# Work beside the weights put ahead of the splits in ScalarE's and VectorE's batches, with other banks for four groups and other orders at the ends of stages

## The chip, the cores and the metric

One core of one Trainium2 chip runs the program. The time is device microseconds of that core, the median of three executions. The profile is of one further execution.

## The reference

Two transformer blocks in float32 on 256 tokens of width 2048, batch 1, depth 1. Cut to what matters:

```python
# first block
h = rms_norm(x, g_mix_pre); proj = h @ w_in               # attention, recurrence, gates
merged = sigmoid(gate_a) * (y_attn @ w_attn_branch) + sigmoid(gate_b) * (y_hgrn @ w_hgrn_branch)
x = x + rms_norm(merged @ w_out, g_mix_post)
gate, up = split(rms_norm(x, g_ffn_pre) @ w_gate_up)
x = x + rms_norm((silu(gate) * up) @ w_down, g_ffn_post)
x = x + rms_norm((p @ w_ple_proj) * sigmoid(rms_norm(x, g_ple_pre) @ w_ple_gate), g_ple_post)
# second block
proj = rmsnorm(x, norm1) @ w_in_2                         # indexed sparse attention, forgetting attention
x = x + mix @ w_o_2
u = rmsnorm(x, norm2) @ w_up_2                            # then a causal convolution of width 3
x = x + (silu(gate) * val) @ w_down_2
out = rmsnorm(x, final_g)
```

## The kernel before, in words

**Weights and splits.** All weights are read once, as a stream of 128x128 tiles, four tiles to a *batch* (also called a tick), two batches to a *unit* of 512 KB that SyncE fetches into one of four buffers `raw`. Each batch has a number; there are 1804. Matmuls run on float32r operands, and full accuracy comes from splitting each operand into a high part, which is the value rounded by a cast, and a low part, the rest. ScalarE makes the high part of a batch (`half`, L1074, `hi<-raw`), VectorE the low part (`low_half`, L1618, `lo<-raw,hi`). The activations are split once, into `XS` and `HS`. TensorE multiplies high by high and low, then low by high (L612, helper `mm`). There are six buffers for split batches (`SPL`), and both engines split five batches ahead (`LOOK`): at batch t they split t+5, whose buffer TensorE frees when it has finished t-1.

**Two kinds of groups.** A `whole` group is 16 tiles along the contraction for 128 output features; its batch has four high and four low matmuls, and a normal one takes four batches. At the start of each big stage four groups run *abreast* (`abreast`), one tile of each in a batch, so that each chunk of the activations is needed only when the previous stage's end has made it. The second kind is the `quarter`: 512 output features, with the tokens as rows, in two halves m of 128 tokens and one PSUM bank each. Its batch does two high and one low matmul for half 0 and the same for half 1, except that for the last three batches (`SKEW`) half 1 is caught up after half 0 is complete. A batch counts as finished with half 1. `quarters` are the gates, the branches, wout, down1, down2, ple, proj, hi, bv, o0 and o1.

**Banks.** `Plan` gives each group its bank. Whole groups take banks 0, 1, 2 in turn (`ring`), the fourth of a set abreast takes bank 7. For the first four groups of gate2 and value2 the banks are written out: 0, 1, 6, 2. o1 quarter 3, just ahead of them, is in `(own + 1) % 3` for half 0 and `(own + 2) % 3` for half 1, where `own` is the bank of bv 1, and quarter 2 in `own` and 7. TensorE waits at a group's first matmul until what the bank held has been read (`clear`).

**The orders.** Each engine's program is a loop over batches. What is not a split is a generator in an `Agenda`: it does its work for one batch and yields the distance of the next. `agenda.run(t)` runs what is due at batch t in the order in which it was entered. On ScalarE (`scalar`) and VectorE (`vector`) the loop does either the agenda first and then the split of t+5, or the split first: this is the set `URGENT` (L1046). It holds the last two batches of each quarter group, three batches around the last one of wout 3, down1 (3,2) and proj 3 (`ENDS`), and the batches at which chunks of the residual cross over to features (`CROSS`). In all other batches the split is first:

```python
            for tick in range(plan.ticks):
                if tick in URGENT:
                    agenda.run(tick)
                if tick + LOOK < plan.ticks:
                    half(tick + LOOK)
```

**Stage ends.** A stage ends with a quarter's half 0 and half 1: ScalarE squares each with a sum by token (`square_quarter`, L1179), VectorE sums the four parts (L1784), ScalarE takes the root (L1259), VectorE the reciprocal (L1790) and scales into `X` (L1621, `make`); `carried` on both engines is this chain. For ple and mix2 VectorE first adds or multiplies the matmul's sum (`product`). TensorE then transposes chunks of X (L651, `cross`), and ScalarE and VectorE write XS (L1372, L1621, `enter`). At o1 VectorE adds the sum into X (`add_to_x`, L1618), and the root of ffn2 is applied later through a matmul with a diagonal (`spread_root`). wout 3 ends at batch 431, the ffn starts at 434; down1 (3,2) ends at 961, ple starts at 966; proj 3 ends at 1031, mix2 starts at 1032; o1 quarter 3 is batches 1268 to 1275, gate2 starts at 1276; hf 0 starts at batch 48.

**Start and end.** `turn` on TensorE transposes the rotated rows of the first three quarters (qkv 0 to 2, L675), and ScalarE copies them out of banks 5 and 6 (L1110 to L1114). VectorE makes the two halves of qkv 0 in batches 26 and 27. At the very end `final` on both engines scales the eight quarters of the output (m, q), and SyncE stores them (L2556) in the order of m and q.

Of the kernel before, what the change touches and what calls it, by code (L numbers as in the profile page):

```python
# [217 lines left out]
class Plan:  # L218


    def __init__(self):
        self.stream, self.units, self.groups, self.by = [], [], [], {}
        ring, n_u, n_t = 2, 0, 0
        for name, sets in phases():
            base = len(self.units) * (UT // BT)
            at = 0
            for s in sets:
                four = len(s) == 4
                for k, g in enumerate(s):
# [8 lines left out]
                    elif four and g.kind in ("gate2", "value2"):  # L238
                        g.bank = (0, 1, 6, 2)[k]
                        ring += -ring % 3  # L240
# [86 lines left out]
def program(nc, d, out):  # L327
# [4 lines left out]
    with ctx:  # L332
# [274 lines left out]
        def tensor(eng, counting=False):  # L607
# [56 lines left out]
            def turn(g):  # L664

                yield TURN[g.i] + (7 if g.i == 0 else 3) - (g.last + 1)
# [379 lines left out]
        URGENT = {g.last - k for g in plan.quarters for k in range(2)}  # L1046
        for n, (_, g, e) in ENDS.items():
            URGENT |= {g.last - 1, g.last, g.last + 1}
        URGENT |= {t for n in CROSS for t in CROSS[n]}

# [15 lines left out]
        def scalar(eng, counting=False):  # L1066
# [29 lines left out]
            def quarter_of_heads(g):  # L1096
# [9 lines left out]
                for k, o in enumerate(a_turned[g.i]):  # L1106
                    yield at + (8 if g.i == 0 else 4) + (4 * k if g.i == 2 else k) - g.last
# [279 lines left out]
            def final():  # L1387

                g = by["down2", (3, 2)]
                for m in range(2):  # L1390
                    square_of_x(g, "final", 3, m)
                    root_of_half("final", m)
                    on.wait_ge(n_dve, ("final", "root", m))
                    for q in (1, 3) if m == 0 else (1,):
                        on.wait_ge(t_dve, ("final", q, m))
                        eng.activation(O[:, m, cut(q)], O[:, m, cut(q)], ACT.Identity,
                                       scale=roots_of("final")[:, m:m + 1]).then_inc(final_act.next((m, q)), 1)
                yield
# [192 lines left out]
            for tick in range(plan.ticks):  # L1591
                if tick in URGENT:
                    agenda.run(tick)
# [7 lines left out]
                if tick not in URGENT:  # L1601
                    agenda.run(tick)
# [11 lines left out]
        def vector(eng, counting=False):  # L1614
# [294 lines left out]
            def carried(name):  # L1909
# [24 lines left out]
                if name == "ffn":  # L1934
                    on.wait_ge(in_x2, 0)
                if name == "mix2":
                    for m in range(2):
                        product(m)
# [9 lines left out]
                else:  # L1948
                    product(0)
# [16 lines left out]
                for tick in sorted(set(parts_at.values()) | set(chunks_at)):  # L1966
                    yield tick - (g.last - 1)
# [29 lines left out]
            def final():  # L1997
# [12 lines left out]
                add_to_x(g, 1)  # L2010
                with_final_gain(g, 1)
                by_its_root(0, 0)
                sum_of_half("final", 1, (g.g, 1))
                by_its_root(0, 2)
# [482 lines left out]
        def sync(eng, counting=False):  # L2497
# [55 lines left out]
            for m in range(2):  # L2553
                for q in range(4):
                    on.wait_ge(final_act if q % 2 and (m, q) != (1, 3) else finals, (m, q))
# [147 lines left out]
```

## Time and profile before

| | us |
|---|---|
| median of three runs | 2668.28 (2668.05 to 2668.54) |
| the profiled execution, its own time | 2668.6 |
| its span, first to last instruction | 2666.8 |
| TensorE matmuls busy | 2641.3 |
| TensorE weight loads busy | 2236.4 |
| VectorE busy | 1867.1 |
| ScalarE busy | 1531.5 |
| GpSimd busy | 39.4 |

The busy times are shares of one span and lie beside one another. Most instructions are short (a split takes 0.6 to 0.7 us), and matmuls overlap, so that busy TensorE is a measure of being fed and not of its peak. The mean DMA rate is 185 GB/s.

### The profile page before, as it was taken

Reading aid. Unit: us, or ns where it says so; the run is one execution under the profiler, and the core shown is the slowest. Engines: PE = TensorE matmul, PEld = TensorE weight load, DVE = VectorE, ACT = ScalarE, POOL = GpSimd, SP = SyncE. Lnnn points to the kernel's source line nnn. Section 1 sums busy time; section 2 is a strip of 40 time slices with the busy share of each in tenths; the row PEclk is TensorE's granted clock in tenths of the full one; section 3 lists DMA queues with packets and bytes.
Section 4 is the critical chain, followed back from the end, with each engine's and each line's share of the span. In section 5 each row is a group of like instructions: output and inputs, shape, how many; then the busy total and the mean of one; then the engine's idle time right before and its main releaser. Section 6 shows DMA issues by size and latency. Waiting matters only on the chain.

```text
span 2666.8 us, 38514 instructions
## 1 busy us (share of the span) xinstructions
PE 2641.3 (99%) x13730; PEld 2236.4 (84%) x13730; DVE 1867.1 (70%) x3539; ACT 1531.5 (57%) x3006; POOL 39.4 (1%) x56
## 2 busy tenths in 40 slices
PE   9999999999999999999999999999999999999998
PEld 7888888888888888888887888888788888888887
DVE  6877565565776567657757678666688758866875
ACT  6675555445655555545557665554566546655664
POOL 0000000000000000000003000000000000000000
PEclk9999999999999999999999999999999999999999
DMA  8555546666656665666655546445556666656565
GB/s 275 153 165 159 181 151 232 194 208 191 190 186 191 205 205 187 190 190 188 189 196 172 165 154 193 154 143 172 168 178 193 190 191 189 189 189 191 189 190 158
DMA packets 136816, 493.08 MB, mean 185 GB/s; under 512 B 15704, under 2 KB 16216, under 8 KB 135856
## 3 DMA queue, kind: packets, MB, share of 16 engines
q1 hardware_dynamic: 134064, 480.04, 57.4%
q0 software_dynamic: 2272, 10.31, 1.2%
q8 instruction: 109, 1.79, 0.3%
q14 instruction: 83, 0.68, 0.1%
q10 hardware_dynamic: 288, 0.26, 0.0%
HBM read 488.44 MB, written 4.21 MB: 185 GB/s over the span
## 4 chain that ended last, share of the span: by engine, by line
PE 96%; DVE 1%; ACT 1%; DMA 1%; issue 1%; SPq 0%; DVEq 0%; ACTq 0%
PE bank L612 95%; DMA raw<-in_ws_mix 1%; PE bank L651 0%; ACT hi L1074 0%; DVE lo L1618 0%; DVE arena L1618 0%; DVE X L1621 0%; PE bank L727 0%; ACT sq_t L1179 0%; ACT arena L1529 0%; PE bank L865 0%; PE bank L675 0%; PE bank L805 0%; DVE XS L1621 0%; DVE arena L1621 0%
## 5 line engine op out<-in xcount | busy, mean ns | idle before, releaser
L1618 DVE TENSOR_TENSOR lo<-raw,hi 128x512 fp32r<-128x512 f32 x1804 | 1235.0, 692 | 740.5 <-ACT hi L1074 642.0
L1074 ACT CAST hi<-raw 128x512 fp32r<-128x512 f32 x1804 | 1107.7, 620 | 896.9 <-PE bank L612 881.0
L612 PE MATMUL bank<-XS,hi 128*128 128x512 f32 x3632 | 1002.4, 397 | 5.2 <-DVE X L1618 2.6
L612 PEld LDWEIGHTS bank<-XS,hi 128*128 128x128 f32 x3632 | 621.9, 189 | 95.5 <-issue 8.7
L612 PEld LDWEIGHTS bank<-XS,lo 128*128 128x128 f32 x3632 | 558.0, 189 | 77.3
L612 PE MATMUL bank<-XS,lo 128*128 128x256 f32 x3632 | 579.2, 281 | 0.0
L612 PE MATMUL bank<-hi,HS 128*128 128x512 f32 x1952 | 545.8, 391 | 0.3 <-ACT hi L1074 0.3
L612 PE MATMUL bank<-hi,XS 128*128 128x512 f32 x1600 | 446.6, 393 | 2.5 <-ACT hi L1074 1.6
L612 PEld LDWEIGHTS bank<-hi,HS 128*128 128x128 f32 x1952 | 364.0, 188 | 75.9 <-ACT hi L1074 1.0
L612 PEld LDWEIGHTS bank<-hi,XS 128*128 128x128 f32 x1600 | 295.6, 188 | 66.7 <-ACT hi L1074 5.6
L612 PE MATMUL bank<-lo,HS 128*128 128x512 f32 x976 | 321.6, 389 | 1.2 <-DVE lo L1618 1.2
L612 PE MATMUL bank<-lo,XS 128*128 128x512 f32 x800 | 259.0, 390 | 0.0
L612 PEld LDWEIGHTS bank<-lo,HS 128*128 128x128 f32 x976 | 183.2, 188 | 40.4 <-DVE lo L1618 2.1
L612 PEld LDWEIGHTS bank<-lo,XS 128*128 128x128 f32 x800 | 150.2, 188 | 31.9
L1618 DVE TENSOR_TENSOR u_t<-u_t,r_t 128x256 f32<-128x256 f32 x200 | 85.1, 426 | 6.8
L612 PE MATMUL bank<-arena 128*128 128x128 f32 (+4 forms) x672 | 88.3, 300 | 0.4 <-ACT arena L1463 0.3
L1621 DVE SCALAR_TENSOR_TENSOR u_t<-u_t,prm 128x255 f32<-128x255 f32 (+1 forms) x176 | 84.9, 484 | 4.3
L1618 DVE TENSOR_TENSOR u_t<-bank,tmp_t 128x256 f32<-128x256 f32 x208 | 86.8, 418 | 0.0
L1080 ACT COPY tmp_t<-bank 128x256 f32<-128x256 f32 x235 | 85.2, 367 | 0.0
L612 PEld LDWEIGHTS bank<-arena 128*128 128x128 f32 (+2 forms) x672 | 71.1, 182 | 11.1 <-issue 3.8
L1618 DVE TENSOR_TENSOR u_t<-u_t 128x256 f32<-128x256 f32 x178 | 75.2, 422 | 2.6 <-ACT u_t L1146 0.8
L1283 ACT ACTIVATE u_t<-u_t,prm 128x256 f32<-128x256 f32 x88 | 53.0, 602 | 19.2 <-DVE u_t L1618 12.3
(198 smaller groups left out, 986.0 us busy)
## 6 DMA issues: line engine op xcount, KB each, us to landing
raw<-in_ws_ffn SPq DMA_DIRECT2D x528, 512.0 KB, 3.6
raw<-in_ws_mix SPq DMA_DIRECT2D x338, 512.0 KB, 3.5
raw<-in_ws_ple SPq DMA_DIRECT2D x35, 512.0 KB, 3.9
arena<-in_gains POOLq DMA_DIRECT2D x4, 1024.0 KB, 5.6
X<-in_xt POOLq DMA_DIRECT2D x1, 2048.0 KB, 10.1
t5rows<-t5row POOLq DMA_DIRECT2D x8, 256.0 KB, 5.1
out<-arena SPq DMA_DIRECT2D x8, 256.0 KB, 2.7
X<-in_x SPq DMA_DIRECT2D x7, 256.0 KB, 6.2
```

The source lines that it names most:

```text
L612: return eng.matmul(o, l, r, start=start, stop=stop, skip_group_check=True)
L1074: eng.copy(hi[:, b % SPL, :], raw[:, u % RAW, part * BW:(part + 1) * BW]).then_inc(halved.next(b), 1)
L1080: eng.copy(low(g), bank[g.bank][:, T:2 * T]).then_inc(copied.next(g.g), 1)
L1283: eng.activation(v, tile(g.u[0]), ACT.Identity, scale=col("cw", 176 + j), bias=col("cb", j)).then_inc(curved.next((g.g, "v")), 1)
L1618: return eng.tensor_tensor(o, a, b, op)
L1621: return eng.scalar_tensor_tensor(out=o, in0=a, scalar=s, in1=b, op0=op0, op1=op1)
```

## The change

ScalarE and VectorE run their agenda ahead of the split in every batch from hf 0 on (batch 48). ScalarE alone excepts the batch before the last of wout 3, down1 (3,2) and proj 3 (`SPLIT_FIRST`). The first four groups of gate2 and value2 get banks `own`, 7, 6 and `(own + 1) % 3`. VectorE's chains at the stage ends let a split in after their first product. qkv 0 is turned two batches earlier. At the very end ScalarE scales one quarter ahead of the square of half 1 instead of two, VectorE scales two quarters of half 0 ahead of the last gain, and the first store is (0, 1). No instruction is added or removed.

```diff
@@ -236,8 +236,10 @@
                     elif g.kind in BANKS:
                         g.banks = BANKS[g.kind][g.q]
                     elif four and g.kind in ("gate2", "value2"):
-                        g.bank = (0, 1, 6, 2)[k]
-                        ring += -ring % 3
+                        own = self.by["bv", 1].banks[0]
+                        g.bank = (own, 7, 6, (own + 1) % 3)[k]
+                        if k == 3:
+                            ring = own + 2
                     elif k == 3 or g.kind == "ql":
                         g.bank = 7
                     else:
@@ -663,7 +665,7 @@
             def turn(g):
-                yield TURN[g.i] + (7 if g.i == 0 else 3) - (g.last + 1)
+                yield TURN[g.i] + (5 if g.i == 0 else 3) - (g.last + 1)
                 for k, _ in enumerate(a_turned[g.i]):
                     if k and g.i == 2:
                         yield TURN[g.i] + 7 - (g.last + 1)
@@ -1043,10 +1045,10 @@
-        URGENT = {g.last - k for g in plan.quarters for k in range(2)}
-        for n, (_, g, e) in ENDS.items():
-            URGENT |= {g.last - 1, g.last, g.last + 1}
-        URGENT |= {t for n in CROSS for t in CROSS[n]}
+        URGENT = {g.last - k for g in plan.quarters for k in range(2)} | set(range(by["hf", 0].first, plan.ticks))
+
+
+        SPLIT_FIRST = {g.last - 1 for _, g, _ in ENDS.values()}
         def freed(x):
@@ -1104,7 +1106,7 @@
                         eng.activation(a_vt[:, m, :], bank[g.banks[m]][:, T:2 * T], ACT.Identity,
                                        scale=roots_of("mix")[:, m:m + 1]).then_inc(t_act.next((g.g, m)), 1)
                 for k, o in enumerate(a_turned[g.i]):
-                    yield at + (8 if g.i == 0 else 4) + (4 * k if g.i == 2 else k) - g.last
+                    yield at + (6 if g.i == 0 else 4) + (4 * k if g.i == 2 else k) - g.last
                     on.wait_ge(a_pe, (g.g, k))
                     src = bank[7 if g.i == 2 else 5 + k]
                     eng.copy(o, src).then_inc(laid.next((g.g, k)), 1)
@@ -1387,14 +1389,20 @@
             def final():
                 g = by["down2", (3, 2)]
-                for m in range(2):
-                    square_of_x(g, "final", 3, m)
-                    root_of_half("final", m)
+
+                def by_its_root(m, q):
                     on.wait_ge(n_dve, ("final", "root", m))
-                    for q in (1, 3) if m == 0 else (1,):
-                        on.wait_ge(t_dve, ("final", q, m))
-                        eng.activation(O[:, m, cut(q)], O[:, m, cut(q)], ACT.Identity,
-                                       scale=roots_of("final")[:, m:m + 1]).then_inc(final_act.next((m, q)), 1)
+                    on.wait_ge(t_dve, ("final", q, m))
+                    eng.activation(O[:, m, cut(q)], O[:, m, cut(q)], ACT.Identity,
+                                   scale=roots_of("final")[:, m:m + 1]).then_inc(final_act.next((m, q)), 1)
+
+                square_of_x(g, "final", 3, 0)
+                root_of_half("final", 0)
+                by_its_root(0, 1)
+                square_of_x(g, "final", 3, 1)
+                root_of_half("final", 1)
+                by_its_root(0, 3)
+                by_its_root(1, 1)
                 yield
             def tables():
@@ -1589,7 +1597,8 @@
                 enter_first(b)
                 half(b)
             for tick in range(plan.ticks):
-                if tick in URGENT:
+                first = tick in URGENT and tick not in SPLIT_FIRST
+                if first:
                     agenda.run(tick)
                 if tick + LOOK < plan.ticks:
                     half(tick + LOOK)
@@ -1598,7 +1607,7 @@
                 if tick == NORM_AT["mix"]:
                     on.wait_ge(in_cst, 0)
                     on.wait_ge(in_prm, 0)
-                if tick not in URGENT:
+                if not first:
                     agenda.run(tick)
             tick = plan.ticks
             while agenda.due:
@@ -1933,9 +1942,10 @@
                 if name == "ffn":
                     on.wait_ge(in_x2, 0)
+                product(0)
+                yield 1
                 if name == "mix2":
-                    for m in range(2):
-                        product(m)
+                    product(1)
                     sum_of_half(n, 0, (g.g, "square", 0))
                     gain(0)
                     sum_of_half(n, 1, (g.g, "square", 1))
@@ -1946,7 +1956,6 @@
                         for m in range(2):
                             make(s, m)
                 else:
-                    product(0)
                     gain(0)
                     sum_of_half(n, 0, (g.g, 0))
                     root_of_half(n, 0)
@@ -1964,7 +1973,8 @@
                 chunks_at = [entered_at(name, c) for c in range(NC)]
                 parts_at = {s: made_at(name, s) for s in range(3, OWN_PARTS[name])}
                 for tick in sorted(set(parts_at.values()) | set(chunks_at)):
-                    yield tick - (g.last - 1)
+                    if tick > g.last:
+                        yield tick - (g.last - 1)
                     for c in range(NC):
                         if chunks_at[c] == tick:
                             if c == 2 and not BEFORE[name]:
@@ -2008,10 +2018,10 @@
                 sum_of_half("final", 0, (g.g, 0))
                 root_of_half("final", 0)
                 add_to_x(g, 1)
+                by_its_root(0, 0)
+                by_its_root(0, 2)
+                sum_of_half("final", 1, (g.g, 1))
                 with_final_gain(g, 1)
-                by_its_root(0, 0)
-                sum_of_half("final", 1, (g.g, 1))
-                by_its_root(0, 2)
                 root_of_half("final", 1)
                 for q in (0, 2, 3):
                     by_its_root(1, q)
@@ -2550,10 +2560,9 @@
             for u in range(13, len(plan.units)):
                 fetch(u)
             rows_of = out.rearrange("(m p) n -> p m n", p=P)
-            for m in range(2):
-                for q in range(4):
-                    on.wait_ge(final_act if q % 2 and (m, q) != (1, 3) else finals, (m, q))
-                    eng.dma_start(rows_of[:, m, cut(q)], O[:, m, cut(q)]).then_inc(stored.next((m, q)), 16)
+            for m, q in ((0, 1), (0, 0), (0, 2), (0, 3), (1, 0), (1, 1), (1, 2), (1, 3)):
+                on.wait_ge(final_act if (m, q) in ((0, 1), (0, 3), (1, 1)) else finals, (m, q))
+                eng.dma_start(rows_of[:, m, cut(q)], O[:, m, cut(q)]).then_inc(stored.next((m, q)), 16)
             eng.wait_ge(stored.sem, 128)
```

## Rows read from the trace of the kernel before

**Rows 1.** The page, busy time of each engine (share of the span) and instructions

```profile
PE 2641.3 (99%) x13730; PEld 2236.4 (84%) x13730; DVE 1867.1 (70%) x3539; ACT 1531.5 (57%) x3006; POOL 39.4 (1%) x56
```

**Rows 2.** Who waited for whom, TensorE: us in total, times, longest us

```profile
PE bank L612 <- ACT hi L1074: 1.9, 3, 1.1
...
PE bank L675 <- ACT arena L1114: 1.0, 1, 1.0
PE bank L845 <- DVE arena L1621: 0.8, 1, 0.8
PE bank L805 <- DVE HS L1621: 0.7, 1, 0.7
PE bank L612 <- DVE u_t L1618: 0.5, 1, 0.5
...
PE bank L612 <- DVE arena L1625: 0.3, 1, 0.3
```

**Rows 3.** Stretches of 40 us: busy us (instructions), granted clock, DMA share, GB/s

```profile
1480.00:1520.00 40.00, 38.15 (x175) 31.34 (x174) 27.55 (x52) 25.63 (x52) 0.00 (x0) 0.96 0.49 150
...
1920.00:1960.00 40.00, 39.16 (x215) 33.97 (x216) 26.11 (x54) 23.46 (x46) 0.00 (x0) 0.96 0.45 138
...
2000.00:2040.00 40.00, 40.00 (x230) 34.91 (x229) 35.87 (x71) 26.32 (x51) 0.00 (x0) 1.00 0.64 196
```

**Rows 4.** Timeline, o1 to gate2: start us, us, engine, line, operation [idle before]

```profile
1917.01 0.39 PE L612 MATMUL bank<-lo,HS 128*128 128x512 f32 x1
1917.34 0.68 DVE L1618 TENSOR_TENSOR X<-X,bank 128x512 f32<-128x512 f32 x1
...
1919.14 0.68 DVE L1618 TENSOR_TENSOR X<-X,bank 128x512 f32<-128x512 f32 x1
...
1919.97 1.86 PE L612 MATMUL bank<-XS,hi 128*128 128x512 f32 x4 [2.57 <-DVE X L1618]
...
1924.54 1.18 PE L612 MATMUL bank<-XS,hi 128*128 128x512 f32 x4
```

**Rows 5.** Timeline, wout to ffn

```profile
658.27 0.60 ACT L1179 ACTIVATE sq_t<-bank 128x512 f32<-128x512 f32 x1 [1.36 <-PE bank L612]
...
658.52 0.39 PE L612 MATMUL bank<-lo,XS 128*128 128x512 f32 x1
...
664.57 1.17 PE L612 MATMUL bank<-XS,hi 128*128 128x512 f32 x4 [0.93 <-DVE XS L1621]
```

**Rows 6.** Timeline, down1 to ple

```profile
1402.35 0.39 PE L612 MATMUL bank<-lo,HS 128*128 128x512 f32 x1
...
1402.89 0.63 ACT L1179 ACTIVATE sq_t<-arena 128x512 f32<-128x512 f32 x1 [2.16 <-DVE arena L1618]
...
1406.83 0.61 ACT L1074 CAST hi<-raw 128x512 fp32r<-128x512 f32 x1
...
1410.73 0.50 PE L612 MATMUL bank<-lo,HS 128*128 128x512 f32 x1 [1.22 <-DVE lo L1618]
```

**Rows 7.** Timeline, proj 3 to mix2

```profile
1509.52 0.44 PE L651 MATMUL bank<-cst,X 128*128 128x128 f32 x2 [1.31 <-DVE X L1621]
```

**Rows 8.** Timeline, the first turn: VectorE's last combination, TensorE at batch 31

```profile
50.77 0.42 DVE L1618 TENSOR_TENSOR arena<-arena 128x256 f32<-128x256 f32 x1
...
50.81 0.61 PE L612 MATMUL bank<-hi,XS 128*128 128x512 f32 x2
```

**Rows 9.** Timeline, the very end

```profile
2657.98 0.69 DVE L1618 TENSOR_TENSOR X<-X,bank 128x512 f32<-128x512 f32 x1
2657.98 1.33 ACT L1396 ACTIVATE arena<-arena,cols 128x512 f32<-128x512 f32 x2 [0.23 <-DVE cols L1790]
...
2659.22 0.61 ACT L1179 ACTIVATE sq_t<-X 128x512 f32<-128x512 f32 x1
...
2659.82 4.04 SPq L2556 DMA_DIRECT2D out<-arena  x8
```

**Rows 10.** The page, DMA issues: KB each, median us from issue to landing

```profile
raw<-in_ws_ffn SPq DMA_DIRECT2D x528, 512.0 KB, 3.6
```

## The prediction

> **What bounds the kernel now.** First the busy times: TensorE works 2641.3 of a span of 2666.8 us [rows 1], so no more than 25.5 us can be won beside it, and the stages themselves are its matmuls. The program's own time is 2668.6 us, 1.8 above the span; the median of the runs is 2668.28, so the profiled execution is 0.3 above it and my sum is taken off 2668.6 and then 0.3 lower. Second, what TensorE waited for: short waits at the ends of stages and of chains, 0.3 to 2.6 us each; the smaller ones are [rows 2], the larger stand in the timelines below. The stretches of 40 us [rows 3] say two more things: in two of them, the only ones inside the span, the granted clock is 0.96, and in the gate2/value2 stage VectorE is busy 35.87 of 40 us. TensorE has 230 matmuls in those 40 us and a batch of that kind has 8, so a batch takes 40 x 8 / 230 = 1.39 us. The rest is read from the timeline at each stage's end [rows 4 to 8].
>
> **The banks of the first four gate2/value2 groups.** The last low matmul of o1 quarter 3 starts at 1917.01; VectorE adds half 0 to X from 1917.34, half 1 only from 1919.14, behind two splits; TensorE resumes at 1919.97, after 2.57 us idle [rows 4]. The first matmul of gate2 0 writes bank 0, which is half 1's. `own` works out as bank 1 (the banks of hi, bv and the ring counted through), so after the change the four groups write 1, 7, 6, 2: only the fourth matmul needs a bank of quarter 3, the one of half 0, and that is read by 1918.02 (1917.34 + 0.68). The fourth matmul would start near 1917.24 + 3 x 0.21 = 1917.9, so 0.2 us of wait remains. The clock: from this pause TensorE runs 3.4 us at half rate (0.04 of 40 us is 1.6 us of lost clock, [rows 3], between the levels 2.4 and 1.2 GHz). By the timeline, from 1917.01 to the first matmul of the third batch at 1924.54 it took 7.53 us where two batches, two transposes and a step need 0.23 + 2 x 1.39 + 0.25 = 3.26. Gain 4.27 - 0.2 = **4.1**; between 2.3 (the half clock stays) and 4.3. The Trainium skill ("TensorE: Matmul & The Clock Gate", What's actually happening) says that the throttled state is the default and activity releases it; the trace agrees here, a stretch at 0.50 after the pause.
>
> Two later waits of the stage go as well. At 1946.60 TensorE waited 0.52 us for a sum that frees bank 0 (u_t, [rows 2]); bank 0 is then no longer one of the first four. And it waited 0.3 us for the diagonal of the ffn2 root, whose table load, root and reciprocal now stand ahead of one split each (0.6 earlier on both engines). With the matmul's own start-up 0.7 + 0.5: gain **1.2**, between 0.5 and 1.3.
>
> **ScalarE's split ahead at the batch before a stage's end.** VectorE's loop has no such exception. At wout 3, down1 (3,2) and proj 3, ScalarE now casts the split of batch last+4 before it squares half 0. That cast needs the buffer of batch last-2, of which half 1 is the first to be caught up.
> - wout to ffn: that batch ends at 658.52 + 0.39 = 658.91; cast to 659.6; the square starts then, not at 658.27 [rows 5]: the chain square, sum, root, X is 1.3 later. It no longer has VectorE's split (0.6) between X and XS. The batch that started at 664.57 after 0.93 idle starts 0.6 later. Loss **0.6**, between 0 and 1.3.
> - down1 to ple: VectorE's sum of half 0 stays where it is; the freeing batch ends at 1402.35 + 0.39 = 1402.74, the cast at 1403.45, so the square moves from 1402.89 by 0.55 [rows 6]. But today the cast of batch 965 comes at 1406.83, after the whole chain, and its low half so late that TensorE waits 1.22 us at 1410.73. That wait goes: transposes 0.55 later, then no wait; the low matmul starts near 1409.8. Gain **0.9**, between 1.5 and a loss of 0.5.
> - proj 3 to mix2: the freeing batch is done before the cast can start, so the cast (0.61) goes straight in, ahead of the root's table load and the square, which move by 0.5; X and the transposes at 1509.52 [rows 7] follow, VectorE's split leaves the chain. Loss **0.3**, between a gain of 0.3 and a loss of 2.
>
> The extra `yield`s in VectorE's `carried` only let its split in where it waited for ScalarE anyway: 0.
>
> **The rest of the batches.** From batch 48 on each engine does batch t's other work, then the split of t+5. Where TensorE waits for such work, the chain gets one cast (0.61, [rows 6]) or one subtraction shorter, and also no longer waits for the batch that frees the split's buffer. So I take as gone: the recurrence's HS (0.7, and 0.2 that its second half adds: **1.0** with the start-up), the norm of kv at L845 (**0.8**), and of the many of 0.3 and under together **0.6**. All these were waits; each can go to 0, none can gain more than it was: 0.8 to 2.7 in sum.
>
> **The first turn.** ScalarE copied bank 5 late, and TensorE waited 1.0 us for L1114 [rows 2] (1.2 with the start-up). Two batches earlier, the copy is out of the way. But the transposes now stand at batch 31, and VectorE's last combination ends only at 50.77 + 0.42 = 51.19 [rows 8]; TensorE's high matmuls of batch 31 start at 50.81 in the same rows, so it pays up to 0.5. Gain **0.7**, between 1.2 and -0.3.
>
> **The end.** ScalarE today scales two quarters (1.33 us from 2657.98) before it squares half 1 at 2659.22; the sum it needs is there at 2658.67. The first store goes at 2659.82 and the eight issues take 4.04 us [rows 9]. With (0,1) first, the stores begin near 2658.7. Square and root of half 1 come 0.5 earlier, of which VectorE's final gain, now after the sum, takes some back; (0,3) waits for that square. I work out the last issue 0.9 earlier and take **0.8**, between 1.2 and 0.
>
> **What it costs.** The split of t+5 is now behind batch t's other work: its cover is five batches, about 7 us. Where VectorE is fullest (the last of [rows 3]) 40 - 35.87 = 4.1 us are left per 28.75 batches, 0.14 us a batch. TensorE's waits name a cast three times, 1.9 us in all [rows 2], none of them in that stage, where TensorE has 40.00 of 40, so the cover holds today. I allow **0.5** for the start of gate2/value2, where four groups end in two batches; between 0 and 3. ScalarE and VectorE stop behind a wait: all of a queue's later work, the split first, waits. The Trainium skill ("TensorE: Matmul & The Clock Gate", Architectural detail: the array is 16x 32x32) has them as strict FIFO, which speaks against the change; by it the time would be the rival of the late splits below.
>
> SyncE's queue moves too: the fetch of unit u (two batches) waits for the low split of batch 2u-7, made in batch 2u-12, and the cast that reads it comes in batch 2u-5. That is seven batches, 9.7 us, against 3.6 from issue to landing [rows 10]; later by one batch's other work, it still fits: 0. POOL's waits name squares and sums that come no later than before by more than the 1.3 above, and only the last parts of X hang on it: 0.
>
> **Sum.** -4.1 - 1.2 + 0.6 - 0.9 + 0.3 - 1.0 - 0.8 - 0.6 - 0.7 - 0.8 + 0.5 = -8.7. Against the execution, 2659.9; against the median, **2659.6 us**.
>
> **Rivals.** 0.2%, 5.3 us, is about what a measurement of this kernel can tell from no change.
> - *Only the banks pay* (0.20). The short waits of the rest are replaced by others as short: the next operand is late. For it: at each stage's end TensorE waits several times in a row, as at 664.57, and work moved on one engine meets the other's queue. Against it: each of them is behind a split in the trace. Time 2668.3 - 4.1 = 2664.2.
> - *The half clock comes elsewhere* (0.13). The ffn and mix2 ends keep pauses near 1 to 2 us, and at mix2, after 1.31 us idle, a half-rate stretch exists already [rows 3, 7]. One more at the ffn end, where the waits grow, costs another 1.6: 2661.2. By the rule of the clock page this is what growing pauses risk.
> - *Late splits, slower* (0.06). In gate2/value2, from batch 1292 on, VectorE waits for ScalarE's copies and activations with its own split still behind. 84 groups of four batches are 336 of these. From 0.14 us of such wait per batch on, VectorE sets the pace; 0.05 beyond it costs 336 x 0.05 = 17 us, so 2659.6 + 17 = 2676.6. Against it: ScalarE is busy only 26.32 of 40 us there [rows 3], and its copy now also comes ahead of its cast.
> - *It does little*: the old set already held all batches at stage ends, and TensorE is idle nowhere in the long stages. True for those 2500 us, and contained in the first rival.
>
> Forecast as summed 0.58; better than 2656.5 0.03. Faster by over 0.2% (below 2662.9): 0.58 + 0.11 of the clock rival + 0.03 + 0.03 of the first = **0.75**; slower **0.06**; between, **0.19**. The range of 8 in 10 goes from 2656.5 (all bounds good but two) to 2664.5 (only the banks pay).
>
> **What would show it.** Right: no idle time of TensorE at the start of gate2 and one stretch of half clock fewer; L675, L805 and L845 gone from its waits; the wait for `lo` at ple gone; the ffn start waiting longer than 0.93. In the long stages, TensorE 40.00 of 40. Wrong: new rows of waits for hi or lo in gate2/value2 (late splits); the 2.57 still there under another bank; the last store no earlier.

## The result and the profile after

The kernel after takes 2655.39 us (median of four runs, 2654.54 to 2656.42) against 2668.16 for the kernel before beside it (four runs, 2667.39 to 2668.54): a ratio of 0.9955 with a 95% interval of 0.9943 to 0.9968. That is 12.8 us where 8.7 was forecast, on the forecast side but 1.1 below the lower end of the range. Its profiled execution took 2655.12 us with a span of 2653.3.

The page, busy time of each engine, answers to [rows 1]. TensorE is busy 5.1 us less with the same 13730 matmuls: what left was idle time, one stretch of slow clock, and starving that the matmul rows count as busy (see the part on why the prediction was off).

```profile
PE 2636.2 (99%) x13730; PEld 2236.2 (84%) x13730; DVE 1871.7 (71%) x3539; ACT 1510.4 (57%) x3006; POOL 38.8 (1%) x56
```

All of TensorE's waits after, against [rows 2] (us in total, times, longest; L612, L651, L675 are now L614, L653, L677, and L1074, L1618, L1621 of the helpers are L1076, L1627, L1630):

```profile
PE bank L653 <- DVE X L1630: 3.7, 5, 1.8
PE bank L614 <- DVE XS L1630: 2.7, 5, 0.8
PE bank L614 <- DVE HS L2426: 1.4, 1, 1.4
PE bank L677 <- DVE arena L1627: 0.8, 1, 0.8
PE bank L614 <- ACT hi L1076: 0.4, 1, 0.4
```

The norm of kv, the recurrence's HS, u_t, the diagonal and ScalarE's copy for the turn are gone. A new one, 0.8 at L677, stands at the turn.

The stretches of [rows 3] in the kernel after. The stretch at mix2 and the one at gate2 both run at 1.00 now:

```profile
1480.00:1520.00 40.00, 37.69 (x189) 31.31 (x188) 28.65 (x58) 26.12 (x55) 0.00 (x0) 1.00 0.51 158
...
1920.00:1960.00 40.00, 40.00 (x231) 35.00 (x230) 32.31 (x68) 26.09 (x52) 0.00 (x0) 1.00 0.53 168
2000.00:2040.00 40.00, 40.00 (x230) 34.95 (x229) 35.10 (x69) 25.61 (x52) 0.00 (x0) 1.00 0.64 194
```

But a stretch of slow clock has appeared elsewhere (5 us each, the number after the engines is the granted clock). TensorE is busy in all of it and in the 15 us ahead of it:

```profile
1780.00:1795.00 15.00, 15.00 (x85) 12.55 (x84) 9.86 (x23) 8.93 (x21) 0.00 (x0) 1.00 0.53 174
1795.00:1800.00 5.00, 5.00 (x21) 3.44 (x20) 4.02 (x13) 0.62 (x1) 0.00 (x0) 0.88 0.32 105
1800.00:1805.00 5.00, 5.00 (x19) 3.85 (x18) 1.79 (x4) 2.22 (x7) 0.00 (x0) 0.78 0.00 0
```

The timeline from o1 to gate2, against [rows 4]: the last low matmul of o1 is followed without idle, and the next batch of gate2 comes 1.64 us later.

```profile
1910.00 0.39 PE L614 MATMUL bank<-lo,HS 128*128 128x512 f32 x1
1910.23 1.33 PE L614 MATMUL bank<-XS,hi 128*128 128x512 f32 x4
1911.40 0.64 PE L614 MATMUL bank<-XS,lo 128*128 128x256 f32 x4
1911.87 1.09 PE L614 MATMUL bank<-XS,hi 128*128 128x512 f32 x4
```

Wout to ffn, against [rows 5]; both waits are part of the same chain:

```profile
659.21 1.03 PE L653 MATMUL bank<-cst,X 128*128 128x128 f32 x6 [0.60 <-DVE X L1630]
...
660.79 1.16 PE L614 MATMUL bank<-XS,hi 128*128 128x512 f32 x4 [0.56 <-DVE XS L1630]
```

Down1 to ple, against [rows 6]: the 1.22 for `lo` is gone, the transposes wait instead, and three batches later the high matmul waits for XS:

```profile
1404.03 0.41 PE L653 MATMUL bank<-cst,X 128*128 128x128 f32 x2 [0.72 <-DVE X L1630]
...
1412.96 0.70 PE L614 MATMUL bank<-hi,XS 128*128 128x512 f32 x2 [0.46 <-DVE XS L1630]
```

Proj 3 to mix2 [rows 7], and the turn [rows 8]:

```profile
1505.63 0.44 PE L653 MATMUL bank<-cst,X 128*128 128x128 f32 x2 [1.79 <-DVE X L1630]
1506.42 0.66 PE L653 MATMUL bank<-cst,X 128*128 128x128 f32 x4 [0.36 <-DVE X L1630]
1507.24 1.16 PE L614 MATMUL bank<-XS,hi 128*128 128x512 f32 x4 [0.17 <-DVE XS L1630]
```

```profile
49.90 0.42 DVE L1627 TENSOR_TENSOR arena<-arena 128x256 f32<-128x256 f32 x1
50.38 0.44 PE L677 MATMUL bank<-cst,arena 128*128 128x128 f32 x2 [0.78 <-DVE arena L1627]
```

The very end [rows 9]: TensorE's last matmul and the stores. The matmul ends at 2645.32 and the first store goes 0.94 later; before it was 2657.78 and 2.04.

```profile
2644.93 0.39 PE L614 MATMUL bank<-lo,HS 128*128 128x512 f32 x1
2646.26 4.19 SPq L2565 DMA_DIRECT2D out<-arena  x8
```

**Where the time went.** I set the start of each batch's first high matmul in one trace against the other; a *step* is by how much the distance changes at a batch. The table sums the steps (us, minus is gained).

| term of the prediction | forecast | measured |
|---|---|---|
| banks, with the clock behind them (batches 1276 to 1278) | -4.1 | -4.2 |
| two later waits of ffn2's stage (1286, 1292) | -1.2 | -1.4 |
| ffn end (434) | +0.6 | +0.6 |
| ple end (965 to 969) | -0.9 | -0.2 |
| mix2 end (1032, 1033) | +0.3 | -0.9 |
| recurrence (277) | -1.0 | -1.2 |
| norm of kv (1084) | -0.8 | -1.0 |
| the many of 0.3 and under | -0.6 | -4.0 |
| first turn (31 to 35) | -0.7 | -0.3 |
| very end | -0.8 | -1.0 |
| late splits | +0.5 | 0 |
| half clock elsewhere (1203, 1204) | 0 | +1.6 |
| sum | -8.7 | -12.0 |

The spans differ by 13.5. The rest, about 1.6, arises in the first 24 batches, where no instruction differs. Two rows hold chance of their own, as the experiments show: the turn, and the clock in the mix2 row (-1.1 of the -0.9).

### The profile page after: what moved, and what is told of

The parts are those of the page before. It is cut to its first block, busy times and chain, and to the rows that moved or that the text cites. A ratio compares the mean times of both kernels' runs of the same rounds, so it can differ in the third digit from the quotient of the medians.

```text
span 2653.3 us, 38713 instructions
## 1 busy us (share of the span) xinstructions
PE 2636.2 (99%) x13730; PEld 2236.2 (84%) x13730; DVE 1871.7 (71%) x3539; ACT 1510.4 (57%) x3006; POOL 38.8 (1%) x56
## 4 chain that ended last, share of the span: by engine, by line
PE 98%; DVE 1%; ACT 0%; issue 0%; DMA 0%; DVEq 0%; SPq 0%; ACTq 0%
PE bank L614 97%; PE bank L653 0%; DVE lo L1627 0%; DVE X L1630 0%; PE bank L729 0%; DVE arena L1627 0%; DVE XS L1630 0%; DMA raw<-in_ws_mix 0%; ACT sq_t L1181 0%; PE bank L867 0%; PE bank L901 0%; ACT hi L1076 0%; PE bank L677 0%; PE bank L694 0%; PE bank L807 0%
## 5 line engine op out<-in xcount | busy, mean ns | idle before, releaser
L1627 DVE TENSOR_TENSOR lo<-raw,hi 128x512 fp32r<-128x512 f32 x1804 | 1233.2, 690 | 659.7 <-ACT hi L1076 548.2
L1076 ACT CAST hi<-raw 128x512 fp32r<-128x512 f32 x1804 | 1098.0, 619 | 696.8 <-PE bank L614 678.1
L614 PE MATMUL bank<-XS,hi 128*128 128x512 f32 x3632 | 1000.2, 396 | 1.6 <-DVE XS L1630 1.6
L614 PEld LDWEIGHTS bank<-XS,hi 128*128 128x128 f32 x3632 | 620.8, 189 | 90.8 <-issue 4.0
L614 PEld LDWEIGHTS bank<-XS,lo 128*128 128x128 f32 x3632 | 557.0, 189 | 77.1
L614 PE MATMUL bank<-XS,lo 128*128 128x256 f32 x3632 | 578.5, 281 | 0.0
L614 PE MATMUL bank<-hi,HS 128*128 128x512 f32 x1952 | 545.6, 391 | 0.0
L614 PE MATMUL bank<-hi,XS 128*128 128x512 f32 x1600 | 448.3, 394 | 1.7 <-DVE XS L1630 1.1
L614 PEld LDWEIGHTS bank<-hi,HS 128*128 128x128 f32 x1952 | 364.0, 188 | 75.5 <-ACT hi L1076 1.3
L614 PEld LDWEIGHTS bank<-hi,XS 128*128 128x128 f32 x1600 | 296.8, 189 | 66.0 <-ACT hi L1076 4.4
L614 PE MATMUL bank<-lo,HS 128*128 128x512 f32 x976 | 321.6, 389 | 0.0
L614 PE MATMUL bank<-lo,XS 128*128 128x512 f32 x800 | 259.4, 390 | 0.0
L614 PEld LDWEIGHTS bank<-lo,HS 128*128 128x128 f32 x976 | 183.2, 188 | 38.8 <-DVE lo L1627 0.4
L614 PEld LDWEIGHTS bank<-lo,XS 128*128 128x128 f32 x800 | 150.5, 188 | 32.0
L1627 DVE TENSOR_TENSOR u_t<-bank,tmp_t 128x256 f32<-128x256 f32 x208 | 87.7, 423 | 51.2 <-ACT tmp_t L1082 50.9
L1630 DVE SCALAR_TENSOR_TENSOR u_t<-u_t,prm 128x255 f32<-128x255 f32 (+1 forms) x176 | 84.8, 483 | 9.0
L1627 DVE TENSOR_TENSOR u_t<-u_t,r_t 128x256 f32<-128x256 f32 x200 | 84.8, 424 | 6.8
L614 PE MATMUL bank<-arena 128*128 128x128 f32 (+4 forms) x672 | 87.4, 299 | 0.0
L614 PEld LDWEIGHTS bank<-arena 128*128 128x128 f32 (+2 forms) x672 | 71.7, 182 | 8.6 <-issue 2.4
L1627 DVE TENSOR_TENSOR u_t<-u_t 128x256 f32<-128x256 f32 x178 | 75.3, 423 | 2.6 <-ACT u_t L1148 0.8
```

What stands on the lines that cost most here:

```text
L614: return eng.matmul(o, l, r, start=start, stop=stop, skip_group_check=True)
L1076: eng.copy(hi[:, b % SPL, :], raw[:, u % RAW, part * BW:(part + 1) * BW]).then_inc(halved.next(b), 1)
L1627: return eng.tensor_tensor(o, a, b, op)
L1630: return eng.scalar_tensor_tensor(out=o, in0=a, scalar=s, in1=b, op0=op0, op1=op1)
```

## The experiments

The first four, with 21 runs of the kernel before (median 2666.45, 2664.98 to 2670.2).

**control**: the kernel before, once more.

> The kernel before, profiled once more. If the 1.75 us by which the changed kernel was ahead at batch 14 already, where no instruction of it differs, is chance in the first loads, this profile's batch 14 starts somewhere else than 27.4 us by a like amount, 0.5 to 2 us. If it is not chance, batch 14 starts within 0.3 us of 27.4 again. Stretches at half clock: by chance, their number or places differ from 1510.6 and 1920.2; by cause, two at the same places within 2 us.

Measured: 2666.93, span 2665.2. The first weight load of batch 14 comes at 25.29 instead of 27.41, 2.1 earlier, and from there on the steps sum to 0.5, of which 0.4 stands at mix2's slow stretch; the slow clock is again at mix2 and gate2. So the start is chance from run to run, and the first profile of before had a late one. In this pair no other step of the table is chance; the later runs show that the turn's is.

**banks_alone**: on the kernel before, only the banks.

```diff
-                        g.bank = (0, 1, 6, 2)[k]
-                        ring += -ring % 3
+                        own = self.by["bv", 1].banks[0]
+                        g.bank = (own, 7, 6, (own + 1) % 3)[k]
+                        if k == 3:
+                            ring = own + 2
```

> Only the four banks. The sum of the prediction has 4.1 for them, and 0.7 for the wait at batch 1292: 4.8 below before, about 2663.4, ratio 0.9982; the batch-by-batch comparison of the two profiles says 3.0 of idle time, 1.2 of half clock and 0.8 at 1292, 5.0. The rival, that the banks only help once the order has put VectorE's sum of half 0 ahead of a split, gives under 2.5: that sum's place is not changed here, so I expect the 4.8 to 5.0.

Measured: 2662.05 (11 runs, 2660.2 to 2663.38), ratio 0.9981 [0.9972, 0.999], 4.4 less. Batches 1276 to 1278 give -4.1, batch 1292 -0.8. The clock is whole at gate2, still slow at mix2, and slow at a new place (20 us stretches):

```profile
1400.00:1420.00 20.00, 18.27 (x80) 14.12 (x79) 17.28 (x32) 13.89 (x32) 16.16 (x16) 0.91 0.42 132
1500.00:1520.00 20.00, 17.91 (x89) 14.77 (x87) 14.92 (x34) 13.80 (x30) 0.00 (x0) 0.91 0.35 114
1900.00:1920.00 20.00, 20.00 (x97) 16.14 (x96) 14.10 (x24) 12.73 (x27) 0.00 (x0) 1.00 0.53 169
```

**order_alone**: on the kernel before, the agenda ahead of the splits with its exception, and VectorE's broken-up chains.

```diff
-        URGENT = {g.last - k for g in plan.quarters for k in range(2)}
-        for n, (_, g, e) in ENDS.items():
-            URGENT |= {g.last - 1, g.last, g.last + 1}
-        URGENT |= {t for n in CROSS for t in CROSS[n]}
+        URGENT = {g.last - k for g in plan.quarters for k in range(2)} | set(range(by["hf", 0].first, plan.ticks))
+        SPLIT_FIRST = {g.last - 1 for _, g, _ in ENDS.values()}
...
```

> The agenda ahead of the splits from batch 48 on, ScalarE's exception and VectorE's chains with it, nothing else. The sum of the prediction has 0.5 (ffn2 root) - 0.6 + 0.9 - 0.3 + 1.0 + 0.8 + 0.6 - 0.5 = 2.4 us of gain: 2665.8. The batch-by-batch comparison has 1.3 before batch 248, 1.15 at the recurrence, 0 at ffn, 0.2 at ple, 3.0 between batches 1078 and 1212 and 0.6 at 1286, so 6.2: about 2662. If the larger is right, the prediction's price for the many small waits was the step that missed.

Measured: 2657.77 (5 runs, 2657.16 to 2660.9), ratio 0.9967 [0.9954, 0.9979], 8.7 less, and -8.8 by the steps from batch 14 on. This is more than the order's terms in my sum give. Steps of -0.1 to -0.8 stand at 133, 137, 205, 244 to 247, 450, 1048, 1078, 1140, 1161, 1175, 1196, 1210, 1212, 1262, 1286 and 1292, and at 1276 to 1278 there is -2.2: with the old banks the wait there is 1.97 instead of 2.57, and the slow stretch behind it stayed away (1.6):

```profile
1912.30 1.17 PE L612 MATMUL bank<-XS,hi 128*128 128x512 f32 x4 [1.97 <-ACT hi L1074]
```

So these 2.2 and the 0.75 at 1292 go with the banks alone and with the order alone, and count once in the whole.

**ends_alone**: on the kernel before, the turn and the very end.

```diff
-                yield TURN[g.i] + (7 if g.i == 0 else 3) - (g.last + 1)
+                yield TURN[g.i] + (5 if g.i == 0 else 3) - (g.last + 1)
...
-                    yield at + (8 if g.i == 0 else 4) + (4 * k if g.i == 2 else k) - g.last
+                    yield at + (6 if g.i == 0 else 4) + (4 * k if g.i == 2 else k) - g.last
...
```

> Only the first turn two batches earlier and the new order and stores at the very end. The prediction has 0.7 + 0.8 = 1.5 us; the two profiles have 0.3 + 0.9 = 1.2 us. So 2666.6 to 2667. A rival: without the agenda ahead of the split, bank 5 is copied no sooner than before the wait at L675, and only 0.9 is left.

Measured: 2665.34 (11 runs, 2663.74 to 2667.2), ratio 0.9994 [0.9986, 1.0003], 1.1 less, which the interval doesn't tell from none. At the turn the steps are +1.1, -0.5 and -1.2, -0.6 together. The slow stretch at mix2 is missing, though nothing near it was edited: it can go without any change at mix2. Its new wait:

```profile
PE bank L675 <- DVE arena L1624: 0.5, 1, 0.5
```

The three medians give 4.4 + 8.7 + 1.1 = 14.2, 1.4 more than the whole. By the steps, with the slow stretches at other places left out, the parts are 4.9, 8.8 and 1.3, and 3.0 of them (2.2 at batches 1276 to 1278, 0.75 at 1292) are counted twice: 12.0, the sum of the table. The medians differ from this by what the clock and the start do in single runs.

The next four: one run each (before, in its one run, 2665.89), set against the trace of after batch by batch.

**no_exception**: ScalarE has no exception, and VectorE's chain is whole again.

```diff
-        SPLIT_FIRST = {g.last - 1 for _, g, _ in ENDS.values()}
+        SPLIT_FIRST = set()
...
-                product(0)
-                yield 1
...
```

> The changed kernel with ScalarE's exception and VectorE's broken-up chains undone together (with the new chains and no exception the two engines would wait for each other), so the three stage ends run as before. By the prediction, from the start of each: ffn starts 0.6 earlier than in the changed kernel, ple 0.9 later with the 1.22 us wait for lo of batch 965 back, mix2 0.3 earlier. By the two profiles: 0.6 at batch 434, ple 0.65 later by batch 966 but without the new 0.5 at batch 969, mix2 0.2 earlier plus what the clock does. So the three nearly cancel: within 0.7 us of the changed kernel.

Measured: 2655.52. The ffn starts 0.6 earlier. At ple the wait of 1.22 for `lo` is back (+0.2 in all by batch 969). Mix2 starts 0.2 earlier. From batch 31 on it is 0.8 faster than after; the turn's wait was 1.3 in this run, with the same turn as after's 0.8. The exception therefore loses at ffn and mix2 what the prediction said, and at ple gains only 0.2.

**exception_ple**: exception and broken-up chain at ple alone.

```diff
-        SPLIT_FIRST = {g.last - 1 for _, g, _ in ENDS.values()}
+        SPLIT_FIRST = {ENDS["ple"][1].last - 1}
...
```

> The exception and the new chain at down1's end alone; wout's and proj 3's ends as before. If the prediction's edge readings hold, ffn starts with the single 0.93 wait instead of 0.60 and 0.56 (0.6 us won), mix2's first transposes wait 1.3 instead of 1.8 (0.2 to 0.5 won), ple as in the changed kernel: about 0.9 us below it if the clock does nothing. The rival is that proj 3's shorter VectorE queue is what kept the half clock away from mix2's start: then a stretch at 0.50 is back near 1506 and mix2 loses 1.1 instead.

Measured: 2654.5. Steps -0.6 at 434 and -0.2 at 1032, nothing at ple. The slow clock is back at mix2 (+1.4) and gone from batch 1203 (-1.6). That looks like the rival, but turn_one_exception_ple below has the same stage ends and no stretch there, so the rival isn't shown.

**old_chain**: after, with VectorE's chain whole as before.

```diff
-                product(0)
-                yield 1
...
-                    if tick > g.last:
-                        yield tick - (g.last - 1)
+                    yield tick - (g.last - 1)
```

> The changed kernel with VectorE's old chains, ScalarE's exception kept. If the broken-up chain only lets a split in where VectorE waits anyway (the prediction's 0), ffn and mix2 start within 0.2 us of the changed kernel, and at ple the wait for lo of batch 965 is back as 1.2 us, since VectorE makes that low half only after the whole chain. If the chain itself got slower through the split, ffn and mix2 start earlier by up to 0.6.

Measured: 2656.97. The ffn starts 0.6 later; at ple the `lo` wait is back; mix2 starts 0.3 later. There are two stretches of slow clock, near 1406 and 1509. The wait for `lo`:

```profile
PE bank L614 <- DVE lo L1627: 1.2, 1, 1.2
```

The extra `yield`s, which I had put at 0, are what makes the exception bearable: ScalarE's square is one cast later, and where VectorE waits for it with its own split undone, `lo` is late. That this is the path is argued from the code; the waits are what the run shows.

**turn_one**: after, with qkv 0 turned one batch earlier than before instead of two (6 for 5 in `turn`, 7 for 6 on ScalarE).

> The first turn one batch earlier than before instead of two. The wait of 0.78 us at batch 31 for VectorE's last combination should be gone, as batch 32 starts after it, and bank 5 is copied one batch later: if the copy still ends before batch 35's turn, this is 0.5 to 0.8 us better at batch 36 than the changed kernel; if not, up to 0.6 of the wait at L677 comes back and it is level.

Measured: 2652.53. Steps of -1.5 at the turn's old place (31) and +0.5 at its new one (32 and 33): 0.9 gained. The transposes stand one batch later and wait for nothing:

```profile
51.56 0.39 PE L614 MATMUL bank<-lo,XS 128*128 128x512 f32 x1
51.79 0.60 PE L677 MATMUL bank<-cst,arena 128*128 128x128 f32 x4
```

No stretch inside the span is slow in this run, 1.6 more. Behind it stands the same stage as above:

```profile
1795.00:1800.00 5.00, 5.00 (x22) 3.51 (x23) 3.74 (x11) 0.52 (x1) 0.00 (x0) 1.00 0.32 105
```

The last four (before: nine runs, median 2667.08).

**look_four**: after, with the splits four batches ahead.

```diff
-        LOOK = 5
+        LOOK = 4
```

> The kernel after with splits four batches ahead instead of five (LOOK = 4). In the trace of after the low part of a batch is written 0.2 to 1.4 us before TensorE needs it in batches 1298 to 1310, near the start of gate2/value2, and by several us nearly everywhere else. Theory that the cover is thin only there: one batch less is 1.39 us, so TensorE must wait for lo or hi in these batches, once by about 1.2 us and then hardly, since a TensorE that is late gives the others time; with the other stage ends 1 to 3 us longer than after's 2655.4, that is 2656.4 to 2658.4. Theory that VectorE is close to setting the pace of the whole stage (my rival of the late splits): waits in most groups up to batch 1600, over 10 us longer, above 2665. Theory that the cover is ample, as my forecast priced it: within 0.5 us of after, no row of waits for lo or hi.

Measured: 2656.49. In gate2 the weight loads now wait for `lo` or `hi` five times:

```profile
1941.88 0.77 PEld L614 LDWEIGHTS bank<-XS,hi 128*128 128x128 f32 x4 [0.35 <-ACT hi L1076]
1943.16 0.53 PEld L614 LDWEIGHTS bank<-XS,lo 128*128 128x128 f32 x4 [0.52 <-DVE lo L1627]
1944.63 0.54 PEld L614 LDWEIGHTS bank<-XS,lo 128*128 128x128 f32 x4 [0.23 <-DVE lo L1627]
1947.45 0.54 PEld L614 LDWEIGHTS bank<-XS,lo 128*128 128x128 f32 x4 [0.17 <-DVE lo L1627]
1949.13 0.53 PEld L614 LDWEIGHTS bank<-XS,lo 128*128 128x128 f32 x4 [0.37 <-DVE lo L1627]
```

The steps from 1297 to 1302 sum to 1.1, and none follows in the 500 batches behind. In the trace of after, the low part of batch 1302 is written 0.2 us before it is needed. So the cover is thin where four groups end close together and nowhere else in the stage; five batches are just enough, and VectorE doesn't set the pace. Elsewhere the start is 1.6 later, the turn gains 1.0 (its wait is gone), batches 245 and 246 gain 0.6, the ffn start 0.8 and gate2's first batches 0.3, the ple end loses 0.4, and a second slow stretch at mix2 costs 1.0. The difference of the two spans, 1.5, is this whole sum and not the cover alone.

**old_order_in_mix2**: after, with the old order in batches 1049 to 1253.

```diff
-  ... | set(range(by["hf", 0].first, plan.ticks))
+  ... | (set(range(by["hf", 0].first, plan.ticks)) - set(range(1049, 1254)))
```

> The kernel after, with batches 1049 to 1253 (mix2's body without its start and its end) back in the old order: split first, except at the last two batches of a quarter. Theory that the many small waits made up the part of the gain that I had sized too low: the steps at 1078, 1084, 1140, 1161, 1175, 1196, 1210 and 1212 come back, 0.2 + 1.0 + 0.35 + 0.25 + 0.2 + 0.3 + 0.5 + 0.15 = 3.0 us, the last ones only if they are in the old order too, and TensorE's weight loads name these waits again; 2658.4 if the half clock at 1798.7 stays, 2656.8 if it goes. Rival, that only the waits which stood ahead of matmuls in the profile of before cost anything (the norm of kv, 0.8): 2656.2.

Measured: 2657.24. The steps are back at the batches named: 0.2 (1078), 1.0 (1084), 0.35 (1140), 0.2 (1161), 0.2 (1175), 0.35 (1196), 0.5 (1210), 0.1 (1212), 2.9 us where 3.0 was expected. From batch 31 to the end it is 3.1 slower than after; its own start was 1.0 earlier, and the slow clock came at 1766 instead of 1799. The rival gave 0.8. Two of its matmul waits:

```profile
PE bank L847 <- DVE arena L1630: 0.8, 1, 0.8
...
PE bank L901 <- DVE arena L1634: 0.3, 1, 0.3
```

**turn_one_timed**: turn_one again, timed.

> The kernel after with the first turn one batch earlier than before instead of two, the same as in the single look, now timed. If the 0.9 us at batches 31 and 32 and the missing stretch of half clock (1.6 us) are properties of the kernel, the median lies 2.5 below after's 2655.4, at 2652.9. If the half clock's absence was chance and comes and goes, 2654.5 with single runs 1.6 us apart. If both were chance, 2655.4.

Measured: 2653.88 (5 runs, 2653.33 to 2657.03), ratio 0.9951 [0.9939, 0.9963]. The steps at batches 31 to 33 are the same, -1.5 and +0.5. But the next turn, near batch 35, now waits for VectorE, a step of +0.66, so that 0.3 is gained in all:

```profile
57.59 0.88 PE L677 MATMUL bank<-cst,arena 128*128 128x128 f32 x6 [0.45 <-DVE arena L1627]
```

The slow clock is there this time, at the place where after has it:

```profile
1795.00:1800.00 5.00, 5.00 (x20) 3.41 (x19) 4.02 (x13) 0.62 (x1) 0.00 (x0) 0.86 0.34 105
```

So the missing stretch of the first run was chance, and the 0.9 is not a fixed property of the kernel either. How late VectorE's combination comes differs from run to run: with the turn two batches earlier TensorE waited 0.47 (ends_alone), 0.78 (after), 1.28 (no_exception) and not at all (look_four). Against after's one profile, one batch earlier gained 0.9, 0.3 and 1.0 in three runs; look_four, with the turn two batches earlier, gained 1.0 too. Which place is better is not settled.

**turn_one_exception_ple**: turn_one and exception_ple together.

> The kernel after with the first turn one batch earlier than before instead of two, and with ScalarE's exception and VectorE's broken-up product at ple alone (ffn and mix2 as in the rest of the kernel). Theory that the two gains lie in different places and add: turn 0.9, ffn 0.65, mix2 0.15, so 1.7 us below after's 2655.4, 2653.7, with the half clock inside the span at one place or none (1.6 more off if none: 2652.1). Theory that one of them only moves a wait to the next place: 2654.5. Theory that what the one look at each showed was chance of the start: within 0.5 of after.

Measured: 2652.67 (5 runs, 2650.32 to 2653.9), ratio 0.9943 [0.993, 0.9957], the lowest of all; the interval overlaps that of after, so that the order of the two rests on the steps. From batch 24 on it is 3.65 ahead of after: 1.0 at the turn, 0.6 at the ffn, 0.5 in small steps up to batch 1046, and 1.6 because no stretch was slow in the profiled run. The ffn's 0.6 is there in all three runs without the exception at that place, so that it adds; the turn's share is partly chance, as said.

## Why the prediction was off

**The step that failed** is the term "of the many of 0.3 and under together 0.6": they gave 4.0. Order_alone shows the whole of it, and old_order_in_mix2 gives 2.9 back in one stage, 1.9 of it from these waits and 1.0 from the kv norm. I had taken their size from TensorE's waits by matmul. Those rows are too small, and some waits aren't there. The kernel before, weight loads, then the matmuls of the same places:

```profile
221.96 0.98 PEld L612 LDWEIGHTS bank<-arena 128*128 128x128 f32 x8 [0.55 <-issue]
...
1598.64 0.42 PEld L845 LDWEIGHTS bank<-cst,arena 128*128 128x128 f32 x4 [0.99 <-DVE arena L1621]
...
1789.71 0.74 PEld L612 LDWEIGHTS bank<-arena 128*128 128x128 f32 x6 [0.52 <-ACT arena L1534]
...
1818.50 0.31 PEld L899 LDWEIGHTS bank<-cst,arena 128*128 128x128 f32 x3 [0.72 <-DVE arena L1625]
```

```profile
221.99 1.15 PE L612 MATMUL bank<-arena 128*128 128x128 f32 x8 [0.16 <-ACT arena L1463]
...
1598.64 0.66 PE L845 MATMUL bank<-cst,arena 128*128 128x128 f32 x4 [0.78 <-DVE arena L1621]
...
1789.71 0.94 PE L612 MATMUL bank<-arena 128*128 128x128 f32 x6
...
1818.50 0.55 PE L899 MATMUL bank<-cst,arena 128*128 128x128 f32 x3 [0.30 <-DVE arena L1625]
```

A matmul's row shows 0.16, 0.78, nothing and 0.30; the weight load's 0.55, 0.99, 0.52 and 0.72. What the order change gave at these four batches (133, 1084, 1196, 1210) is 0.4, 1.0, 0.3 and 0.5: between the two rows, or about the larger. The Trainium skill ("Perfetto Trace Analysis", Tensor Engine Instruction) says why such a row can't be taken at its word: the end of a TensorE slice is computed from the instruction's size and not observed. By that rule, the trace agrees: at 1789.71 the matmul row shows no wait, the weight load's shows 0.52, and 0.3 was gained when the wait left. The weight load's row alone is no price either. These loads waited for `hi` 18 times in the kernel before and as often in the kernel after, where TensorE starves less:

```profile
PEld bank L612 <- ACT hi L1074: 10.0, 18, 1.5
PEld bank L614 <- ACT hi L1076: 9.1, 18, 1.1
```

What a gap costs is the distance from start to start of equal batches.

Point by point. **Banks**: right in size, by banks_alone, including the clock: the three profiles with the pause of 2.57 have a slow stretch behind it, and none of the eleven others has one there. The order alone gives 2.2 of it too. **Two later waits**: right in size; but both go with the order alone, and only the one at 1292 with the banks alone. **ffn**: right, +0.6, and exception_ple takes it off again. **ple**: half right. The `lo` wait went, as forecast. But the transposes came 0.4 later and a wait for XS of 0.46 followed at batch 969, which I hadn't looked for; 0.2 is left of 0.9. **mix2**: the wait grew by 0.2, as forecast; that the slow stretch behind it left was not in the sum, and ends_alone shows that it can leave without any edit there. Another stood at batch 1203, so that one stretch fewer is the balance, as forecast; that these two errors (-1.1, +1.6) nearly cancel is luck. **Turn**: the copy's wait went, but VectorE's combination ended at 50.32 and TensorE waited 0.78 instead of at most 0.5. That wait is 0 to 1.28 from run to run, so the measured 0.3 is one draw; it lies in the range given for it. **VectorE's `yield`s**: priced 0; without them the ffn start is 0.6 and mix2's 0.3 later, and the `lo` wait at ple stays. The gain at ple that I had put down to ScalarE's cast needs both edits. **The end**: right. **Late splits**: no wait in gate2/value2, so the allowance of 0.5 was not needed there (one weight load, at batch 245, does wait 0.4 for `lo`; with its neighbours 244 to 247 it still gained 0.5); look_four shows that one batch less takes 1.1.

The forecast's sum is 3.3 us short of the table's. The many short waits were put 3.4 too low; the errors of all other terms cancel to 0.1, which is luck. With terms of the right size and the clock as it came, the sum would have been 12.0. Of the measured 12.8 the last 0.8 is within what the start does by chance; the runs of before alone spread over 5.2 us.

## What to carry to other kernels

Where an engine is 99% busy, look for its short waits in the gaps of its weight loads, price them by the start-to-start distance of equal batches, and count them all: some fourteen waits of 0.1 to 0.5 us were worth nearly as much here (4.0) as the one of 2.6 with its clock (4.2). Put what TensorE waits for ahead of what has slack, and measure the slack where several groups end together, as it decides how far that may go. At the end of a stage price each change of order on both engines at once: an exception on one costs what the other does while it waits. And before a small step is put down to an edit, look for it in runs without the edit: a turn's 0.9 and a slow stretch's 1.6 came and went here by chance.

## What the runs showed of the hardware

The stretches at half clock move, and don't need a pause. In fourteen profiles they lay near 1406, 1509, 1766, 1799 or 1918, one or two in a run and in two runs none; each costs about 1.6 us. The same kernel had none in one run and one near 1799 in the next (the windows of turn_one and turn_one_timed above). Near 1799 and 1766 TensorE's matmul rows have no idle time ahead (its weight loads have gaps of 0.33 at some of the lookups); what it ran in the last 3 us ahead were matmuls with 128 to 256 columns and the lookups on 8 rows, among them these of the kernel after:

```profile
1797.32 0.43 PE L614 MATMUL bank<-picks 8*128 8x128 f32 x2
1797.68 0.70 PE L614 MATMUL bank<-arena 128*128 128x256 f32 x2
1798.31 0.50 PE L614 MATMUL bank<-picks 8*128 8x256 f32 x2
1798.74 2.02 PE L614 MATMUL bank<-hi,XS 128*128 128x512 f32 x4
```

The fourth takes 2.02 us for four matmuls that take 1.17 elsewhere. The Trainium skill ("TensorE: Matmul & The Clock Gate", What's actually happening) has recent activity decide the level. That fits the pauses; that TensorE counted as busy by its rows can also be throttled is what these rows add. What decides between 1766, 1799 and none was not settled.
